# A fused decoder layer on eight cores: norm statistics, attention mask and sample sequences at other places in the static order

### What does this kernel compute?

```python
def _layer(h, ln_mix, w_in, lb, hg_norm, sinks, w_out, ln_mlp, w_up, w_down, S0, ck=None, cv=None):
    xn = _rmsnorm(h, ln_mix)                                   # D_MODEL = 1024
    zq, zf, zi, zg, sq, sk, sv = _split(xn @ w_in)             # 4 x 512 | 512, 128, 128
    o_hg, S_new = _hgrn2(zq, zf, zi, zg, lb, hg_norm, S0)      # gated linear recurrence, 4 heads of 128 x 128 state
    q = sq.reshape(B, T, SWA_Q_HEADS, SWA_HEAD_DIM)            # 8 heads of 64, 2 key/value heads
    k = sk.reshape(B, T, SWA_KV_HEADS, SWA_HEAD_DIM)
    v = sv.reshape(B, T, SWA_KV_HEADS, SWA_HEAD_DIM)
    if ck is None:
        o_swa = _swa_prompt(q, k, v, sinks)                    # softmax over the last 128 keys and a sink
    else:
        o_swa, k_buf, v_buf = _swa_sample(q, k, v, ck, cv, sinks)
    h = h + jnp.concatenate([o_hg, o_swa], axis=-1) @ w_out
    u = _rmsnorm(h, ln_mlp) @ w_up                             # D_FF = 4096
    h = h + jnp.square(jax.nn.relu(u)) @ w_down
    return h, S_new, k_buf, v_buf

y = _rmsnorm(h, ln_final)
```

### What was edited?

The change moves steps in the shared order and what goes with that; no arithmetic of the result changes. In `attention_steps` the recurrence's scores and their mask (h1) stand ahead of the softmax front (s1). The first norm of group 1 goes among group 0's input projection. The norm steps of g+2, with the reload of the residual and the transposes, stand at 18, 20, 22 + 9j instead of 11, 13, 15 + 4j. In the sample, the bf16 state and the masked keys of sequence q+1 are made in step sqa of q (the keys in two buffers, the second being t1), the whole sample block begins somewhat later, and its last steps (h3s to n2) move into the MLP of group 7, where the sample's up matmuls are distributed over later columns.

```diff
--- before.py
+++ after.py
@@ -91,7 +91,7 @@
         p, pp = j - 1, j - 2
         now, before = j < G, 0 <= p < G
         if now:
-            out += [("s1", g, j, 0), ("h1", g, j)]
+            out += [("h1", g, j), ("s1", g, j, 0)]
         if before:
             out.append(("s3", g, p, 1))
         if now:
@@ -138,7 +138,7 @@
         for c in range(4):
             out += [(("up", g, half * 16 + c * 4 + i), 1.73) for i in range(4)]
             if g == NG - 1:
-                out += [(("up", SMP, half * 16 + c * 4 + i), 0.45) for i in range(4)]
+                out += [(("up", SMP, half * 16 + d * 4 + i), 0.45) for d in ([], [0], [1], [2, 3])[c] for i in range(4)]
         for nh in range(2):
             tiles = [(g, j) for j in range(G)] + ([(SMP, 0)] if g == NG - 1 else [])
             out += [(("dn", q, half, nh, j), 3.46) for q, j in tiles]
@@ -178,8 +178,7 @@
         if s[0] == "sqb" and s[2] % 3 and k < len(soft):
             out.append(soft[k])
             k += 1
-    out += soft[k:] + [("h3s", g, 0), ("h3", g, 0), ("h3b", g, 0), ("out", g, 0, 0), ("out", g, 0, 1), ("n2", g, 0)]
-    return out
+    return out + soft[k:]
 
 
 def whole_order():
@@ -191,13 +190,10 @@
             order.append(("n1T", 0, j - 1))
     order.append(("n1T", 0, G - 1))
     order += [s for s, _ in a]
-    order += merge(b, spread(gate_steps(0), 2.0, 15.0))
+    order += merge(b, spread(gate_steps(0), 2.0, 15.0) + spread([("n1", 1, j) for j in range(G)], 3.0, 12.0))
     a, b = inproj_steps(1)
-    norms = []
-    for j in range(G):
-        norms.append((("n1", 1, j), 0.0))
-        norms.append((("n1T", 1, j), 0.6))
-    first = merge(norms + b + a, spread(attention_steps(0), 0.3, 36.0) + spread(gate_steps(1), 32.0, 40.5))
+    norms = [(("n1T", 1, j), 0.6) for j in range(G)]
+    first = merge(norms + b + a, spread(attention_steps(0), 0.3, 34.0) + spread(gate_steps(1), 30.0, 38.0))
     order += first
     for g in range(NG):
         other = []
@@ -205,24 +201,25 @@
             if g > 0 and g + 2 < NG:
                 other.append((("xs", g + 2, j), 5.3))
             if g + 2 < NG:
-                other.append((("n1", g + 2, j), 11.0 + 4 * j))
-                other.append((("xr", g + 1, j), 13.0 + 4 * j))
-                other.append((("n1T", g + 2, j), 15.0 + 4 * j))
+                other.append((("n1", g + 2, j), 18.0 + 9 * j))
+                other.append((("xr", g + 1, j), 20.0 + 9 * j))
+                other.append((("n1T", g + 2, j), 22.0 + 9 * j))
             elif g == NG - 2:
                 other.append((("xr", g + 1, j), 2.0))
         if g + 2 < NG:
             a, b = inproj_steps(g + 2)
-            other += spread(attention_steps(g + 1), 0.5, 80.0)
+            other += spread(attention_steps(g + 1), 3.0 if g else 9.0, 80.0)
             other += spread([s for s, _ in a], 84.0, 96.0) + spread([s for s, _ in b], 96.5, 108.0)
             other += spread(gate_steps(g + 2), 97.0, 109.0)
         elif g == NG - 2:
             a, b = inproj_steps(SMP)
             other += [(("n1", SMP, 0), 20.0), (("n1T", SMP, 0), 26.0)]
             other += spread(attention_steps(g + 1), 0.5, 56.0)
-            other += spread([s for s, _ in a], 58.0, 66.0) + spread([s for s, _ in b], 66.5, 72.0)
-            other += spread(gate_steps(SMP), 67.0, 73.0) + spread(sample_steps(), 73.5, 109.5)
+            other += spread([s for s, _ in a], 58.0, 70.0) + spread([s for s, _ in b], 71.0, 77.0)
+            other += spread(gate_steps(SMP), 71.0, 77.0) + spread(sample_steps(), 78.0, 109.5)
         else:
-            other += [(("n2T", SMP, 0), 1.0)]
+            other += [(("h3s", SMP, 0), 0.5), (("h3", SMP, 0), 2.0), (("h3b", SMP, 0), 4.0), (("out", SMP, 0, 0), 6.0),
+                      (("out", SMP, 0, 1), 6.0), (("n2", SMP, 0), 8.0), (("n2T", SMP, 0), 11.5)]
         order += merge(mlp_steps(g), other)
     return with_fins(order)
 
@@ -422,7 +419,7 @@
     Bs.qs_seq = view(U, 3 * 512, [512])
     Bs.ckb, Bs.cvb, Bs.kcT = (view(U, 2560 + i * 2048, [16, 128]) for i in range(3))
     Bs.S0b = [view(U, 8704 + i * 512, [512]) for i in range(2)]
-    Bs.ktm = view(U, 9728, [512])
+    Bs.ktm = [view(U, 9728, [512]), t1]
     PTf, PTn = S_bf, O_n
     swm = sb("swm", [16, 8], BF16)
     S0 = [sg_t[:, i * 512:(i + 1) * 512] for i in range(1, 4)]
@@ -781,7 +778,7 @@
                 bk = take_short(u)
                 e.wait_ge(*ktm_ok(q))
                 for h in range(4):
-                    ins = mm(bk[:, hs4[h]], lhsT=B.ktm[:, hs4[h]], rhs=B.v_tok[:, 0, hs4[h]], start=True, stop=True)
+                    ins = mm(bk[:, hs4[h]], lhsT=B.ktm[q % 2][:, hs4[h]], rhs=B.v_tok[:, 0, hs4[h]], start=True, stop=True)
                 ins.then_inc(*pe_short.tick(u))
             elif k == "ss1":
                 kv = s[2]
@@ -1044,6 +1041,16 @@
             tt(out=diff[:, :, 128:129], in0=sk.unsqueeze(2), in1=mxs.unsqueeze(2), op=ALU.subtract)
             tt(out=diff[:, :, 0:128], in0=view4, in1=bc(mxs, 128), op=ALU.subtract).then_inc(*diff_ok.tick(u))
 
+        def sequence_keys(q):
+
+            e.wait_ge(*act_short(("T", SMP, 0)))
+            if q >= 2:
+                e.wait_ge(*pe_short(("P", SMP, q - 2)))
+            else:
+                e.wait_ge(*om_hg((NG - 1, G - 1)))
+            v.tensor_scalar(out=Bs.ktm[q % 2], in0=kt_tok, scalar1=seqmask[:, q:q + 1], scalar2=None,
+                            op0=ALU.mult).then_inc(*ktm_ok.tick(q))
+
         for s in order:
             k, g = s[0], s[1]
             B, TB, nt = buf(g), width(g), tiles_of(g)
@@ -1179,7 +1186,9 @@
                     ins.then_inc(*dve_short.tick(u))
                 else:
                     tt(out=v4(ATm), in0=v4(sbank(u)), in1=bm(maskc, 4), op=ALU.mult).then_inc(*dve_short.tick(u))
-            elif k == "h2" and g != SMP:
+            elif k == "h2" and g == SMP:
+                sequence_keys(0)
+            elif k == "h2":
                 j = s[2]
                 u = ("P", g, j)
                 pv = tile_before(g, j)
@@ -1200,6 +1209,8 @@
                 pv = (NG - 1, G - 1) if g == SMP else tile_before(g, j)
                 if pv is not None:
                     e.wait_ge(*om_hg(pv))
+                if g == SMP:
+                    e.wait_ge(*pe_short(("P", g, 15)))
                 stt(out=t1, in0=OB, scalar=hgn[:, 0:1], in1=rstd, op0=ALU.mult, op1=ALU.mult).then_inc(*t1_ok.tick((g, j)))
             elif k == "out":
                 i = xslot(g, s[2])
@@ -1237,13 +1248,8 @@
                 e.wait_ge(*rs_ok(f))
                 stt(out=xs, in0=xs, scalar=stat[npos[f] % NST][2][:, 0:1], in1=gfin, op0=ALU.mult,
                     op1=ALU.mult).then_inc(*fin_ok.tick(f))
-            elif k == "sqa":
-                q = s[2]
-                e.wait_ge(*act_short(("T", g, 0)))
-                if q:
-                    e.wait_ge(*pe_short(("P", g, q - 1)))
-                v.tensor_scalar(out=B.ktm, in0=kt_tok, scalar1=seqmask[:, q:q + 1], scalar2=None,
-                                op0=ALU.mult).then_inc(*ktm_ok.tick(q))
+            elif k == "sqa" and s[2] < 15:
+                sequence_keys(s[2] + 1)
             elif k == "sqb":
                 q = s[2]
                 u = ("P", g, q)
@@ -1344,6 +1350,13 @@
             build(mnt, "mnt", ([[-8, 16], [-1, 8]], 0, 1, GE, 0.0), ([[8, 16], [0, 8]], 7, -1, GE, 0.0))
             build(rsel, "rsel", ([[0, 16], [-1, 8]], 0, 1, ALU.not_equal, 1.0), value=0.0)
 
+        def state_rows(q):
+
+            e.wait_ge(*s0_in[q % NS0](q))
+            if q >= 2:
+                e.wait_ge(*pe_O((SMP, "q", q - 2)))
+            p.tensor_copy(out=Bs.S0b[q % 2], in_=S0[q % NS0]).then_inc(*s0b_ok.tick(q))
+
         for s in order:
             k, g = s[0], s[1]
             B, TB = buf(g), width(g)
@@ -1378,12 +1391,10 @@
                 cs = slice(0, 128) if g == SMP else slice(j * 128, (j + 1) * 128)
                 p.tensor_tensor(out=om_of(g, j)[:, 0:4, :], in0=v4(t1), in1=B.sgT[:, :, cs],
                                 op=ALU.mult).then_inc(*om_hg.tick((g, j)))
-            elif k == "sqa":
-                q = s[2]
-                e.wait_ge(*s0_in[q % NS0](q))
-                if q >= 2:
-                    e.wait_ge(*pe_O((SMP, "q", q - 2)))
-                p.tensor_copy(out=B.S0b[q % 2], in_=S0[q % NS0]).then_inc(*s0b_ok.tick(q))
+            elif k == "h2":
+                state_rows(0)
+            elif k == "sqa" and s[2] < 15:
+                state_rows(s[2] + 1)
             elif k == "sqb":
                 q = s[2]
                 for h in range(4):
```

### What did one profiled run look like?

How to read it: one execution, slowest core, us unless ns; L and a number is a source line. 1 busy time by engine, 2 the same in 40 slices (tenths; PEclk the granted TensorE clock), 3 DMA queues, 4 the chain that set the end, 5 groups by cost and what they waited for, 6 DMA issues and landing times.

```text
span 1876.2 us, 28680 instructions; the slowest of 8 cores (1853.6 to 1876.2 us)
## 1 busy us (share of the span) xinstructions
PE 1585.4 (85%) x9301; PEld 771.0 (41%) x9301; DVE 869.4 (46%) x1894; ACT 655.3 (35%) x1228; POOL 148.4 (8%) x200
## 2 busy tenths in 40 slices
PE   5576699995999799995999798989998897556998
PEld 2233244442444344442444344444444344223553
DVE  2464565154541665164542665166524662234223
ACT  3436633253233433253233523353325313102222
POOL 2011011001100000000000000000000010121000
PEclk9788899997999899997999999998999998778999
DMA  9584679769574733465233724373335419443241
GB/s 199 116 204 88 155 164 162 185 171 230 159 210 148 237 123 113 168 177 198 105 135 126 246 112 157 126 229 124 118 140 183 152 62 228 154 137 124 93 155 79
DMA packets 73454, 290.61 MB, mean 155 GB/s; under 512 B 10944, under 2 KB 28352, under 8 KB 50496
## 3 DMA queue, kind: packets, MB, share of 16 engines
q1 hardware_dynamic: 59872, 254.70, 40.3%
q0 software_dynamic: 13440, 34.08, 11.9%
HBM read 276.18 MB, written 48.63 MB: 173 GB/s over the span
## 4 chain that ended last, share of the span: by engine, by line
PE 70%; DVE 11%; DMA 7%; issue 6%; ACT 4%; SPq 1%; POOL 0%; DVEq 0%; ACTq 0%; POOLq 0%
PE pb L610 31%; PE pb L763 24%; PE pb L750 6%; DMA XR<-x 4%; PE pb L617 3%; DMA wr<-wbf 2%; PE pb L630 2%; DVE s_mx L1038 1%; DVE s_bt L1096 1%; DVE pb L1126 1%; DVE XR L1238 1%; ACT s_rl L981 1%; DVE s_ATm L1181 1%; PE pb L670 1%; PE pb L640 1%
## 5 line engine op out<-in xcount | busy, mean ns | idle before, releaser
L610 PE MATMUL pb<-s_hnT,wr 128*128 128x512 bf16 x2048 | 507.7, 398 | 2.9 <-DVE s_hnT L1080 2.8
L763 PE MATMUL pb<-wr,aT 128*128 128x512 bf16 x2112 | 484.5, 385 | 4.4 <-DVE s_vS L1118 4.3
L763 PEld LDWEIGHTS pb<-wr,aT 128*128 128x128 bf16 x2112 | 206.5, 99 | 247.3 <-issue 18.8
L981 ACT ACTIVATE s_rl<-pb 128x512 bf16<-128x512 f32 (+1 forms) x288 | 160.1, 561 | 418.5 <-PE pb L610 409.4
L1231 DVE SCALAR_TENSOR_TENSOR XR<-pb,s_hrs,XR 128x512 f32<-128x512 f32 x132 | 99.1, 751 | 437.5 <-PE pb L763 437.3
L610 PEld LDWEIGHTS pb<-s_hnT,wr 128*128 128x128 bf16 x2048 | 200.5, 102 | 234.0 <-issue 45.8
L610 PE MATMUL pb<-xnT,wr 128*128 128x512 bf16 (+1 forms) x1152 | 245.4, 370 | 11.1 <-DMA wr<-wbf 7.9
L1222 DVE TENSOR_TENSOR aT<-s_rl 128x512 bf16<-128x512 bf16 (+1 forms) x288 | 128.9, 450 | 224.4 <-ACT s_rl L981 223.3
L610 PEld LDWEIGHTS pb<-xnT,wr 128*128 128x128 bf16 x1152 | 110.0, 100 | 136.7 <-issue 20.9
L832 ACT ACTIVATE s_junk<-XR 128x1024 bf16<-128x1024 f32 x99 | 104.1, 1052 | 95.7 <-DMA XR<-x 40.8
L750 PE MATMUL pb<-wr,s_omT 128*128 128x512 bf16 x464 | 107.4, 383 | 5.3 <-POOL s_omT L1379 4.5
(11 more groups left out here) (184 smaller groups left out, 1496.1 us busy)
## 6 DMA issues: line engine op xcount, KB each, us to landing
wr<-wbf SPq DMA_DIRECT2D x155, 1024.0 KB, 6.5
XR<-x SPq DMA_DIRECT2D x64, 512.0 KB, 9.1
wr<-wall POOLq DMA_DIRECT2D x58, 512.0 KB, 11.0
wbf<-wr SPq DMA_DIRECT2D x21, 1024.0 KB, 10.4
y<-XR SPq DMA_DIRECT2D x32, 512.0 KB, 7.3
wr<-wbf SPq DMA_DIRECT2D x7, 512.0 KB, 5.7
sg<-st SPq DMA_DIRECT2D x9, 256.0 KB, 6.1
ss<-sg SPq DMA_DIRECT2D x9, 256.0 KB, 2.4
```

The source lines that it names most:

```text
L610: ins = mm(bk[:, 0:TB], lhsT=W[:, h, k, :], rhs=src[:, k, :], start=k == 0, stop=k == 7)
L763: ins = mm(bk, lhsT=aT(g)[:, fl, j * 128:(j + 1) * 128], rhs=W[:, f, :], start=fl == 0, stop=fl == 15)
L981: act(out=r[:, 0:TB], in_=dbank(s)[:, 0:TB], func=AF.Relu).then_inc(*act_dense.tick(s))
```

### What were the times without the change?

| what | before |
|---|---|
| time, median of 3 runs | 1877.1 us (1874.64 to 1881.08) |
| time of the profiled execution | 1877.31 us |
| its span on the slowest core, core 3 (the cores: 1853.6 to 1876.2) | 1876.2 us |
| TensorE matmuls busy | 1585.4 us, 85% |
| VectorE busy | 869.4 us, 46% |
| ScalarE busy | 655.3 us, 35% |
| GpSimd busy | 148.4 us, 8% |
| granted TensorE clock, mean by core | 0.935 to 0.942 |
| DMA | 290.61 MB, mean 155 GB/s |
| an x tile of 512 KB, from issue to landing, median | 9.1 us |
| VectorE's softmax front for half a tile's heads (copy, maximum, difference) | 0.61, 0.70, 0.68 us |
| chain that ended last, by engine | PE 70%, DVE 11%, DMA 7%, issue 6%, ACT 4% |

### What was predicted before the run?

TensorE, busy for 85% of the span, was taken to set the end. Terms of 35 + 30 + 30 + 12 + 10 = 117 us, less 35 us given back, left 82 us gained: 1795 us, between 1755 and 1840 us.

### Did it help?

Change in run time: -5.1%.

The changed kernel takes 1779.0 us (median of 4 runs, 1777.7 to 1798.6) against 1878.3 us before: ratio 0.9488, 95% interval 0.9442 to 0.9534, 99 us less.

What follows compares the result with a forecast made beforehand.

Steps and rivals of the forecast that it cites:

- The x tile holding up ScalarE: Norm statistics of g+2, moved from 11 to 18 of the period's work, no longer stall ScalarE: 35 us saved.
- Mask before softmax: Masked scores on VectorE: the mask frees the PSUM bank before about 2 us of softmax; 30 us saved.
- Sample sequences: State cast on GpSimd and masked keys made one sequence ahead: 30 us saved, another 10 us from the clock.
- The clock's part: In the sample sequences, at a granted clock of 0.81, shorter gaps should raise the clock: another 10 us.
- The start: Norms of group 1 over group 0's projection: 12 of 32.4 us saved, the longest wait being for the first x.
- What was to be given back: Over the kernel, filled gaps bring the next waits forward (residual tile, GpSimd's cast and scale, weights): 35 us lost.
- late residual tiles: Residual tile, loaded only after its norm, is needed sooner after its issue; part of the 35 us given back.
- the way to the slower side: Residual loads late in each of six periods, holding a PSUM bank: 108 us lost, 1903 us; slower given 5%.

### Why the prediction came near, and which of its terms was wrong

The forecast was 1795 us from 1877 us; 1779 us was measured. Two pieces made most of the 99 us: masking the recurrence's scores before the softmax front (34 us more, when put back alone) and making the state cast and masked keys one sequence ahead (35 us more). The norms of group 1 over group 0's projection are 14 us, the norms of g+2 with the attention's later start together 3 us, which is within the noise. These four add up to 86 us. Each was measured with the others in place, so they need not add up to the whole, and no run assigns the other 13 us.

**The x tile holding up ScalarE: the cause was right, the term failed.** The prediction gave 35 us for taking the norm statistics of g+2 later, when their x tile has landed. That ScalarE stood in the norm statistics is what the chain of waits of the kernel before shows in its second period:

```profile
418.27 22.04 DMA XR<-x
...
440.45 1.16 ACT s_junk L832 x2
...
441.69 0.30 ACT s_tv L844
...
442.07 0.04 ACT s_rs L846
...
442.21 0.61 ACT s_rl L981
```

The Relu of the MLP could not start until the tile, 22 us under way, had been squared. The Trainium skill, "TensorE: Matmul & The Clock Gate", section "Architectural detail: the array is 16× 32×32, not 1× 128×128", says that ScalarE's and VectorE's queues are strictly first in, first out; the trace agrees, with 14.7 us of ScalarE idle ahead of that tile's square. With the norms at their new place and the attention left where it was, the kernel took 1743 us; with the norms at the old place as well, 1782 us: 38 us, near the forecast, and ScalarE's waits for x were 12.4 us instead of 39.9 us. The second of these times lies 3 us from that of the whole change, because the diff also starts the attention of g+1 at 3 (9 for group 1) instead of 0.5, and that alone cost 36 us (1779 us against 1743 us). The prediction gave this edit no term, and the description of the change does not name it, though the diff has it. The prediction took the 43.3 us of waits at L708 (L705 after) for the cost of the attention probabilities; their longest wait did fall from 17.3 to 3.7 us, but the waits for the probabilities and their masked transposes together were 51.5 us before and 59.6 us after. In the changed kernel TensorE's timeline at the sixth period's start reads:

```profile
1185.41 0.39 PE L659 MATMUL pb<-s_kT,U 64*128 64x256 bf16 x4
1185.74 1.90 PE L607 MATMUL pb<-s_hnT,wr 128*128 128x512 bf16 x8
1191.32 0.38 PE L667 MATMUL pb<-s_ident,s_P 128*128 128x128 bf16 x4 [3.68 <-ACT s_P L967]
1191.55 2.88 PE L607 MATMUL pb<-s_hnT,wr 128*128 128x512 bf16 x8
```

and with the attention at 0.5:

```profile
1160.80 0.39 PE L659 MATMUL pb<-s_kT,U 64*128 64x256 bf16 x4
1161.12 3.63 PE L607 MATMUL pb<-s_hnT,wr 128*128 128x512 bf16 x15
1165.84 0.38 PE L667 MATMUL pb<-s_ident,s_P 128*128 128x128 bf16 x4 [1.09 <-ACT s_P L967]
```

L659 makes the softmax scores and L667 transposes the probabilities, about 5 us of VectorE and ScalarE work later. Between them lies one dense group of 8 matmuls in the first case (1.9 us) and two in the second (3.6 us; one of the 16 is missing from the record), so TensorE stands 3.7 us instead of 1.1 us. The step positions and the dense work fall against each other like two rulers, and a shift of 2.5 changed which steps share a gap.

The whole traces bear this out in part. On core 3 of both kernels, from 180 to 1400 us, every wait for the probabilities stands where one or two dense groups lie between scores and transposes. With the later start six places with one group cost 21.9 us and fifteen with two cost 15.9 us; with the attention at 0.5 three with one group cost 6.6 us and twenty with two cost 9.4 us. So a gap of two also became cheaper, and the count is not the whole cause. The recurrence's scores in turn waited 19.9 us instead of 4.9 us for their operands, and of the gain on the six cores with complete records 24 us are idle time of TensorE and 9 us the time of the same matmuls. That the later start costs 36 us is measured; that it does so mainly through these gaps is argued, as no run changed the number of matmuls in a gap by itself.

**Mask before softmax: right.** 30 us were forecast for masking the recurrence's scores ahead of the softmax front, 34 us measured. The reason given, that VectorE frees the PSUM bank sooner, holds: with the old order on TensorE and ScalarE and only VectorE's order changed, the kernel took 1771 us, against 1813 us with the old order everywhere. VectorE in the latter:

```profile
1214.99 0.69 DVE L1133 COPY_PREDICATED pb<-s_mcur,pb 128x512 f32<-128x512 uint32 x1
1215.79 0.69 DVE L1035 TENSOR_REDUCE s_mx<-pb 128x4 f32<-128x512 f32 x1
...
1216.93 0.69 DVE L1042 TENSOR_TENSOR s_diff<-pb,s_mxs 128x512 f32<-128x512 f32 x1
1217.53 0.42 DVE L1233 TENSOR_TENSOR aT<-s_rl 128x512 bf16<-128x512 bf16 x1
1217.86 0.69 DVE L1188 TENSOR_TENSOR s_ATm<-pb,s_maskc 128x512 bf16<-128x512 f32 x1
```

The mask (L1188) needs none of the lines above it; TensorE had finished its scores at about 1213 us, and the bank stays full 2.9 us longer for them. Moving the matmuls on TensorE as well was no help (1779 us against 1771 us). It does move the softmax scores nearer to their transposes, but the waits for the probabilities are not what it lost by: they were 42.0 us with it and 47.0 us without. Those 8 us stay open.

**Sample sequences: right.** 40 us were forecast for making the state cast and the masked keys one sequence ahead, 30 of waits and 10 of clock. With both made in the sequence's own step again the kernel took 35 us more, and that period 40 us more in an execution that was 9 us over the median. Before, 11 of the 16 state products waited for a cast that stood behind the previous state's scaling on GpSimd:

```profile
1667.63 1.05 POOL L1393 TENSOR_TENSOR sg<-sg,s_decs 128x512 f32<-128x512 f32 x1 [6.03 <-DVE sg L1253]
1668.62 1.07 POOL L1386 CAST U<-xnT 128x512 bf16<-128x512 f32 x1
```

GpSimd had idled for 6 us, with the next state already there to be cast: from 1600 to 1730 us it never waited for the load of a state. The clock's part came too: 0.86 to 0.91 in that period, and 13 us less of busy TensorE for the same matmuls. Without the lookahead it was 0.85 again, with TensorE busy for 198.5 us as before the change (198.8 us). The Trainium skill, "TensorE: Matmul & The Clock Gate", section "What's actually happening", says that a gate passes fewer of the array's clock pulses when it has been little busy. The changed kernel agrees: after the 3.7 us wait above the next 8 matmuls took 2.88 us instead of 1.90, at a granted clock of 0.66 over those 4 us, a mix of its two levels, 1.2 and 2.4 GHz; over the 9 us before it was 1.00.

**The clock elsewhere: given no term.** The prediction counted it for the sample sequences alone. Over the whole kernel the same 9301 matmuls took 28 us less (mean of six cores), of which the sample's period has about 13 (core 3). Putting back the order of mask and softmax cost these cores 22 us of idle TensorE and 14 us in the time of the matmuls, at a clock of 0.960 instead of 0.969. So a piece that was put back can hold both.

**The start: size right, one reading wrong.** 12 us were forecast for the norms of group 1 over group 0's projection, 14 us measured, with 18 us at the start itself. The first, longest wait was put down to x; VectorE in fact waited last for the norm weights (lnmix), loaded behind x:

```profile
DVE s_xnb L1031 <- DMA s_lnmix<-lnmix: 13.0, 1, 13.0
```

**What was to be given back.** 35 us were set aside for late residual tiles, GpSimd and late weights. Late residuals, also the way to the slower side, did not appear: in the changed kernel VectorE has no wait for a reload of x among its 40 longest. GpSimd's cast still held TensorE for 5.6 us, and weights for about 14 us where it was 19 us before. The loss that did occur, 36 us by the attention's start, is another one and has the same size by chance, so the forecast was nearer than its reasons.

### What carries over to other kernels?

Where all engines follow one static order, put the short step that frees a shared bank ahead of long work on the same engine, and a load's consumer behind the landing of its data, since one early consumer blocks all that follows it. Before shifting a block of interleaved steps, here by 2.5 us of dense work, count the dense matmuls that lie between a producer and its consumer in either order. Undo each part of a compound edit by itself: here one line gave away 36 of the 38 us that its neighbour brought. And where many short waits go, the same matmuls can take less time as well, so give the clock a term there.

### What did the runs show of the hardware that was not expected?

The load of a 512 KB x tile took a median of 9.1 us from issue to landing over the whole kernel before, but 17.7 us in its window from 410 to 445 us, where GpSimd's casting weight loads, weight stores, results and x tiles ran together and the DMA engines were busy nearly throughout. From 418 to 441 us:

```profile
418.00:441.00 23.00, 11.17 (x75) 5.46 (x73) 6.39 (x17) 5.42 (x9) 2.17 (x3) 0.85 1.01 237
```

The changed kernel had such a stretch as well, from 785 to 814 us in its fourth period, with a DMA share of 0.99 and 28 us for one tile. So the median of 9.1 us did not tell when these tiles were safe to use, and the DMA share of their stretch was the warning in both cases.
